# Slot rows shifted by one behind the extra pieces, products without a reader in the routing, and the last down weights by rows

**Trace summary.** One profiled execution on the slowest core, in us unless ns is written; L12 is line 12 of the kernel. 1 busy time (PEld: TensorE's weight loads), 2 busy tenths in 40 slices (PEclk: granted clock), 3 DMA queues, 4 the chain that ended last, 5 costly groups with the idle time before them and its releaser, 6 DMA issues.

```text
span 1658.7 us, 18156 instructions
## 1 busy us (share of the span) xinstructions
PE 1360.0 (82%) x7027; PEld 739.3 (45%) x7027; DVE 670.9 (40%) x979; ACT 365.2 (22%) x655; POOL 36.0 (2%) x73
## 2 busy tenths in 40 slices
PE   4999999999999999987777677587677677777766
PEld 1558898888887787832122122122122122122111
DVE  2426899998998898640010010010010011011101
ACT  2224455455554343311001001001001001001000
POOL 2001002100000000000000000000000000000000
PEclk9989999999999999998898999998898888898899
DMA  9996997566769888989999999999999999999997
GB/s 342 397 375 237 368 349 271 177 236 210 252 229 341 317 326 324 403 364 424 425 424 426 424 425 424 424 426 423 425 425 402 425 425 425 424 424 426 424 412 297
DMA packets 134979, 609.41 MB, mean 367 GB/s; under 512 B 18664, under 2 KB 18664, under 8 KB 87276
## 3 DMA queue, kind: packets, MB, share of 16 engines
q1 hardware_dynamic: 126280, 603.66, 91.4%
q10 hardware_dynamic: 8616, 4.58, 0.9%
HBM read 606.08 MB, written 2.10 MB: 367 GB/s over the span
## 4 chain that ended last, share of the span: by engine, by line
PE 45%; DMA 38%; DVE 8%; issue 3%; ACT 3%; SPq 2%; ACTq 0%; DVEq 0%
DMA arena<-in_w_gate_up 19%; DMA arena<-in_w_up 11%; PE bank L1038 8%; DMA arena<-in_w_ada 7%; PE bank L638 5%; PE bank L640 5%; PE bank L639 5%; PE bank L1074 4%; PE bank L988 3%; PE bank L1092 3%; DVE arena L1546 3%; DMA arena<-in_w_down 2%; DVE w_lo L1534 2%; PE bank L690 2%; SPq L456 2%
## 5 line engine op out<-in xcount | busy, mean ns | idle before, releaser
L1038 PE MATMUL bank<-arena 128*32 128x512 f32 x2048 | 392.3, 706 | 162.6 <-DMA arena<-in_w_gate_up 91.2
L638 PE MATMUL bank<-w_hi,hT_hi 128*128 128x512 f32 (+2 forms) x768 | 284.7, 371 | 11.0 <-DVE arena L1888 4.4
L1038 PEld LDWEIGHTS bank<-arena 128*32 128x32 f32 x2048 | 85.7, 125 | 459.3 <-DMA arena<-in_w_gate_up 166.4
L640 PE MATMUL bank<-w_lo,hT_hi 128*128 128x512 f32 (+2 forms) x768 | 276.0, 359 | 0.0
L639 PE MATMUL bank<-w_hi,hT_lo 128*128 128x512 f32 (+2 forms) x768 | 275.5, 359 | 0.0
L1188 ACT ACTIVATE w_hi<-arena 128x1024 fp32r<-128x1024 f32 (+2 forms) x192 | 180.3, 947 | 218.0 <-PE bank L640 209.2
L1534 DVE TENSOR_TENSOR w_lo<-arena,w_hi 128x1024 fp32r<-128x1024 f32 (+2 forms) x192 | 206.7, 1084 | 19.1 <-ACT w_hi L1188 18.4
L1074 PE MATMUL bank<-arena 128*32 128x512 f32 x896 | 144.7, 698 | 42.0 <-DMA arena<-in_w_down 36.1
L1546 DVE SCALAR_TENSOR_TENSOR arena<-arena,cond 128x1024 f32<-128x1024 f32 x128 | 164.1, 1282 | 15.6 <-DMA arena<-in_w_ada 15.5
L638 PEld LDWEIGHTS bank<-w_hi,hT_hi 128*128 128x128 f32 x768 | 144.8, 189 | 36.2 <-DVE w_lo L1534 15.0
L639 PEld LDWEIGHTS bank<-w_hi,hT_lo 128*128 128x128 f32 x768 | 144.9, 189 | 12.2 <-issue 0.2
(11 more groups left out here) (227 smaller groups left out, 981.1 us busy)
## 6 DMA issues: line engine op xcount, KB each, us to landing
arena<-in_w_gate_up SPq DMA_DIRECT2D x128, 1024.0 KB, 19.7
arena<-in_w_up SPq DMA_DIRECT2D x128, 1024.0 KB, 20.6
arena<-in_w_down SPq DMA_DIRECT2D x128, 1024.0 KB, 19.5
arena<-in_w_ada SPq DMA_DIRECT2D x128, 512.0 KB, 6.0
arena<-in_w_in SPq DMA_DIRECT2D x48, 768.0 KB, 4.6
arena<-in_w_ada SPq DMA_DIRECT2D x32, 1024.0 KB, 9.7
arena<-in_w_in SPq DMA_DIRECT2D x24, 752.0 KB, 6.6
arena<-in_w_out SPq DMA_DIRECT2D x16, 1024.0 KB, 7.3
```

Source lines behind the costliest of these rows:

```text
L638: nc.tensor.matmul(out, hi, w_hi[:, s, cols_], start=start, stop=False)
L640: return nc.tensor.matmul(out, hi, w_lo[:, s, cols_], start=False, stop=stop)
L1038: mm = nc.tensor.matmul(bank[b][e * CAP:(e + 1) * CAP, :], hG[i][c_][:, j, e * CAP:(e + 1) * CAP], slot[:, j * FE:(j + 1) * FE], start=(c_ ...
```

**Starting point.**

- time, median of 3 executions: 1655.44 us (1654.06 to 1656.27)
- the profiled execution's own time: 1660.44 us
- its span: 1658.7 us
- mean granted TensorE clock: 0.935
- PE busy: 1360.0 us (82%)
- DVE busy: 670.9 us (40%)
- ACT busy: 365.2 us (22%)
- HBM read, written: 606.08 MB, 2.10 MB (367 GB/s over the span)
- chain that ended last: PE 45%; DMA 38%; DVE 8%; issue 3%; ACT 3%; SPq 2%

**Task.**

```python
def hier_moe(h, w_group, b_group, w_expert, b_expert, w_gate_up, w_up, w_down):
    ...
    g_logits = (hf @ w_group).astype(jnp.float32) + b_group.astype(jnp.float32)
    g_prob = jax.nn.softmax(g_logits, axis=-1)
    g_idx = jnp.argmax(g_logits, axis=-1)
    ...
    top_p, top_i = lax.top_k(e_prob, EXPERT_TOP_K)
    ...
    for g in range(N_GROUPS):
        a = jnp.einsum('nd,edf->nef', hf, w_gate_up[g])
        u = jnp.einsum('nd,edf->nef', hf, w_up[g])
        act = jax.nn.silu(a) * u * comb[:, g, :, None]
        out = out + jnp.einsum('nef,efd->nd', act, w_down[g])
```

**Modification.** Three things are changed. In the first quad a step from 4 on goes to the row before the one that it took (step 4 to row 0, step 5 to row 1 and so on, written (s + 2) % 3), and steps 4 to 6 wait for the step four before them, no longer three; the later quads use the shifted rows throughout. TensorE makes 8 bf16 products of 128 x 512 whose result nobody reads while it waits for the routing, and 3 more before the first gather. The last quad loads its down weights of steps 8 to 10 as whole rows, like the other quads, and only those of step 11 in four column blocks of 256 KB for each expert; the scatter of a column block follows the block of step 11. The last store is cut in two by tokens.

```diff
--- before.py
+++ after.py
@@ -232,6 +232,7 @@
         landed = [sem(f"landed{i}") for i in range(RING)]
         piece_landed = [[sem(f"piece_landed{r}_{e}") for e in range(QE)] for r in range(ROWS)]
         extra_landed = [sem(f"extra_landed{e}") for e in range(EXTRA)]
+        tail_landed = [sem(f"tail_landed{q}") for q in range(4)]
         ada_landed = [sem(f"ada_landed{i}") for i in range(ADA_RING)]
 
         consts, rstd_ok, qk_pow, ada_zero, staged = map(sem, ("consts", "rstd_ok", "qk_pow", "ada_zero", "staged"))
@@ -344,6 +345,10 @@
 
         def one(i):
             return bass.ds(i, 1)
+
+        def row_of(s, first=False):
+
+            return s if first and s < ROWS else (s + 2) % ROWS
 
         def dense_half(i):
 
@@ -448,30 +453,36 @@
                                  ).then_inc(landed[i % RING], 16)
                     ada_beside(K_OUT // 2 + 8 * u + i)
 
-            def load_piece(quad, s, e, blocks=False):
+            def load_piece(quad, s, e, first=False):
 
                 ex = one(quad * QE + e)
-                slot = piece_slot[s % ROWS][:, e, :]
+                row = row_of(s, first)
+                slot = piece_slot[row][:, e, :]
                 if s < 8:
                     sp.dma_start(slot.rearrange("p (j f) -> p j f", j=4),
                                  (gate_v if s < 4 else up_v)[:, ex, s % 4, :, :].rearrange("p a j f -> p (a j) f")
-                                 ).then_inc(piece_landed[s % ROWS][e], 16)
+                                 ).then_inc(piece_landed[row][e], 16)
                 else:
-                    if blocks:
-                        o = (s - 8) * 512
-                        sp.dma_start(slot.rearrange("p (k d) -> p k d", k=4),
-                                     down_v[:, ex, :, o:o + 512].rearrange("p a k d -> p (a k) d")
-                                     ).then_inc(piece_landed[s % ROWS][e], 16)
-                    else:
-                        sp.dma_start(slot, down_v[:, ex, s - 8, :].rearrange("p a d -> p (a d)")
-                                     ).then_inc(piece_landed[s % ROWS][e], 16)
-
-            def load_quad(m, quad, blocks=False):
-
-                for s in range(STEPS):
+                    sp.dma_start(slot, down_v[:, ex, s - 8, :].rearrange("p a d -> p (a d)")
+                                 ).then_inc(piece_landed[row][e], 16)
+
+            def load_quad(m, quad, steps=STEPS):
+
+                for s in range(steps):
                     for e in range(QE):
                         sp.wait_ge(piece_used, m * PIECES + (QE * (s - ROWS) + e + 1))
-                        load_piece(quad, s, e, blocks)
+                        load_piece(quad, s, e)
+
+            def load_last_quad(m, quad):
+
+                load_quad(m, quad, STEPS - 1)
+                for q in range(4):
+                    for e in range(QE):
+                        if q == 0:
+                            sp.wait_ge(piece_used, m * PIECES + (QE * (STEPS - 1 - ROWS) + e + 1))
+                        sp.dma_start(piece_slot[row_of(STEPS - 1)][:, e, q * 512:(q + 1) * 512],
+                                     down_v[:, one(quad * QE + e), 3, q * 512:(q + 1) * 512].rearrange("p a d -> p (a d)")
+                                     ).then_inc(tail_landed[q], 16)
 
             def load_extra(x):
 
@@ -479,17 +490,17 @@
                              gate_v[:, x, 3, :, :] if x < QE else up_v[:, 0, 0, :, :]).then_inc(extra_landed[x], 16)
 
             sp.wait_ge(t_bank, 8)
-            load_piece(0, 0, 0)
+            load_piece(0, 0, 0, True)
             ada_of(K_MOE - 6)
             ada_of(K_MOE - 5)
-            load_piece(0, 0, 1)
-            load_piece(0, 0, 2)
+            load_piece(0, 0, 1, True)
+            load_piece(0, 0, 2, True)
             ada_of(K_MOE - 4)
-            load_piece(0, 0, 3)
+            load_piece(0, 0, 3, True)
             ada_of(K_MOE - 3)
             for e in range(QE):
                 split_before(K_MOE // 2 + e)
-                load_piece(0, 1, e)
+                load_piece(0, 1, e, True)
                 if e == 1:
                     ada_of(K_MOE - 2)
             ada_of(K_MOE - 1)
@@ -497,7 +508,7 @@
             load_extra(3)
             sp.wait_ge(split_used, CREDIT + K_MOE)
             for e in range(QE):
-                load_piece(0, 2, e)
+                load_piece(0, 2, e, True)
             sp.wait_ge(x1_ok, 8)
             load_extra(4)
             sp.wait_ge(logit_bank, 2)
@@ -507,26 +518,32 @@
             load_extra(2)
             for s in range(ROWS + 1, STEPS):
                 for e in range(1 if s == ROWS + 1 else 0, QE):
-                    sp.wait_ge(piece_used, QE * (s - ROWS) + e + 1)
-                    load_piece(0, s, e)
+                    sp.wait_ge(piece_used, QE * (s - ROWS - (1 if s <= 2 * ROWS else 0)) + e + 1)
+                    load_piece(0, s, e, True)
             with sp.Fori(1, NQ - 1) as quad:
                 load_quad(quad, quad)
-            load_quad(NQ - 1, NQ - 1, blocks=True)
+            load_last_quad(NQ - 1, NQ - 1)
             sp.wait_ge(route_ok, 1)
             over = sp.value_load(flag[0:1, 0:1], min_val=0, max_val=1)
             with sp.If(over > 0):
                 with sp.Fori(1, NPASS) as ps:
                     with sp.Fori(0, NQ - 1) as quad:
                         load_quad(ps * NQ + quad, quad)
-                    load_quad(ps * NQ + (NQ - 1), NQ - 1, blocks=True)
+                    load_last_quad(ps * NQ + (NQ - 1), NQ - 1)
 
                 sp.wait_ge(sc_out, CREDIT + 8 * NQ * NPASS)
                 sp.nop()
             for q in range(4):
 
-                sp.wait_ge(sc_out, CREDIT + 8 * NQ - 2 * (3 - q))
-                sp.dma_start(out_v[:, :, q * 512:(q + 1) * 512], x2[:, :, q * 512:(q + 1) * 512]).then_inc(stored, 16)
-            sp.wait_ge(stored, 16 * 4)
+                if q < 3:
+                    sp.wait_ge(sc_out, CREDIT + 8 * NQ - 2 * (3 - q))
+                    sp.dma_start(out_v[:, :, q * 512:(q + 1) * 512], x2[:, :, q * 512:(q + 1) * 512]).then_inc(stored, 16)
+                else:
+                    for t in range(NT):
+                        sp.wait_ge(sc_out, CREDIT + 8 * NQ - 1 + t)
+                        sp.dma_start(out_v[:, t, q * 512:(q + 1) * 512], x2[:, t, q * 512:(q + 1) * 512]
+                                     ).then_inc(stored, 16)
+            sp.wait_ge(stored, 16 * 5)
 
 
         @block.gpsimd
@@ -931,14 +948,23 @@
             logits(6)
             x1_transposed(7)
             logits(7)
+            pe.wait_ge(consts, 3)
+
+            def without_reader(times):
+
+                for _ in range(times):
+                    nc.tensor.matmul(bank[1][:, :], ones_b[:, :], ones_b[:, 0:1].broadcast_to([P, 512]),
+                                     start=True, stop=True)
+
+            without_reader(8)
             pe.wait_ge(sel_ok, 1)
-            pe.wait_ge(consts, 3)
             nc.tensor.matmul(bank[5][:, 0:NE], tri[:, :], sel[:, 0, :], start=True, stop=True)
             nc.tensor.matmul(bank[5][:, NE:2 * NE], tri[:, :], sel[:, 1, :], start=True, stop=False)
             nc.tensor.matmul(bank[5][:, NE:2 * NE], ones_b[:, :], sel[:, 0, :], start=False, stop=True)
             nc.tensor.matmul(bank[5][:, 2 * NE:3 * NE], ones_b[:, :], sel[:, 0, :], start=True, stop=False)
             nc.tensor.matmul(bank[5][:, 2 * NE:3 * NE], ones_b[:, :], sel[:, 1, :], start=False, stop=True
                              ).then_inc(rank_bank, 1)
+            without_reader(3)
 
             def gather_first():
 
@@ -1019,9 +1045,9 @@
                                                  hot_w[:, t, i * P:(i + 1) * P], ident[:, :])
                 mm.then_inc(g_hotT, 1)
 
-            def wait_piece(m, s, e):
-
-                pe.wait_ge(piece_landed[s % ROWS][e], m * (16 * STEPS // ROWS) + 16 * (s // ROWS + 1))
+            def wait_piece(m, s, e, first=False):
+
+                pe.wait_ge(piece_landed[row_of(s, first)][e], m * (16 * STEPS // ROWS) + 16 * (s // ROWS + 1))
 
             def columns_step(m, i, s0, b, c_, extra):
 
@@ -1031,10 +1057,10 @@
                         x = {ROWS: e, ROWS + 1: EXTRA - 1 if e == 0 else None}.get(s) if extra else None
                         if j == 0 and x is not None:
                             pe.wait_ge(extra_landed[x], 16)
-                            pe.sem_inc(piece_landed[s % ROWS][e], 16)
+                            pe.sem_inc(piece_landed[row_of(s)][e], 16)
                         elif j == 0:
-                            wait_piece(m, s, e)
-                        slot = extra_slot[x] if x is not None else piece_slot[s % ROWS][:, e, :]
+                            wait_piece(m, s, e, extra)
+                        slot = extra_slot[x] if x is not None else piece_slot[row_of(s, extra)][:, e, :]
                         mm = nc.tensor.matmul(bank[b][e * CAP:(e + 1) * CAP, :], hG[i][c_][:, j, e * CAP:(e + 1) * CAP],
```

(67 more changed lines are left out.)

**Predicted.** Transfers were taken to bound the kernel from the first expert step, TensorE waiting for weights. The terms 4.9 + 0.3 + 1.8 + 1.0 + 4.4 + 0.5 gave about 13 us: 1642.6 us, between 1639.0 and 1648.0.

**Outcome.** New time over old: 0.9976, so close to no change.

The changed kernel takes 1653.28 us (median of 12 executions, 1649.34 to 1659.52), the kernel before 1657.15 us (median of 12, 1654.06 to 1663.57). The ratio is 0.9976, with a 95% interval of 0.9964 to 0.9987: faster by about 4 us, where 13 were forecast.

The account below looks back on a forecast made before the run.

Parts of the forecast that it names:

- the products without a reader: Ahead of the first gather: they raise TensorE's clock and free row 0 earlier, adding at most 0.3 us.
- the new end: Last quad and last store: faster loads, less work behind the last landing and a halved store, 7.7 us in sum.
- no later stretch leaves the transfers short: After the first quad: nearly all of the 4.9 us of idle time won there reaches the end.
- The shift of the rows: First quad, 720 to 730 us: loads issued once row 0 is free remove 4.9 us of idle transfer time.
- the three pieces issued at the release of row 0: First quad: 3.1 MB or 7.4 us of transfer, enough to reach the next release.
- The clock of the first gather: First gather: eight matmuls go from 5.16 to 3.4 us, row 0 free at about 720.8 us; at most 0.3 us.
- The transfers ended: Last quad: rows at 424 rather than 400 GB/s save 1.8 us; early stores no longer competing, about 1 us.
- Behind the last landing: End: down products fall from 5.32 to about 0.9 us, the 3.70 us of scatter stays; 4.4 us won.
- halving the last store: Last store, at the end of the kernel: cutting it in two gives 0.5 us.
- The way to a slower kernel: Last step at half clock plus a later slot wait: 1659 us; chance of slower 0.02.
- Half clock in the last step: Last step: TensorE alternates short blocks and scatters, piling some 12 us behind the last landing instead of 9.
- a later slot wait: After the first quad: a wait for a slot gives the early gain back, part of the 1659 us case.

**Why the prediction was only partly right.**

Forecast were 13 us and 1642.6 us; measured were about 4 us and 1653.3 us (ratio 0.9976). The direction was right, the size was not. Of the 9 us between the two, the products without a reader account for about 5 (forecast +0.3, alone -4.6) and the new end for about 4 (forecast 7.7, alone 3.6). What follows is read from eight traces: of the two kernels, and of six variants that have one part of the change alone, or the whole change with no products, with five, or with eleven cut to 32 columns.

**The main cause: the products without a reader cost about 5 us, where I gave them a gain of 0.3.** With the products left out, the changed kernel goes from 1653.28 to 1647.86 us, a ratio to the kernel before of 0.9941. Added alone to the kernel before, they make it slower, 1.0027 (1.0014 to 1.0040). Their work is harmless: it fills idle time of TensorE during the routing, and cut from 512 to 32 columns they left the changed kernel as slow (ratio 0.9980). Their number is not: with five in place of eleven the ratio was 0.9939, as good as with none. They stand ahead of the loop over the expert groups and move its instructions. Behind the jump back, TensorE gets its instructions in parts: counted from the landing of the last up weights, a first part at about 6.7 us and a second at 12.0 to 12.6 us, in all eight traces, each 1.3 to 1.9 us behind a transfer of 16 KB on the instruction queue. Without the products the first part reaches over 13 matmuls and transposes of the gather, and the wait for the second is 0.7 to 1.3 us. With eleven it ends behind 3 matmuls, and TensorE stands still for 3.99 us and then runs five matmuls at a mean granted clock of 0.57. At the first turn of the loop the down products then begin 25.8 us after that landing (20.8 in the kernel before, 21.3 in the changed kernel without the products), the next load is issued at 31.1 us (24.4 and 27.2), and the transfers, which bound the experts, miss 4.8 us (382 against 423 GB/s over 50 us). The step that failed was the sentence that no later stretch leaves the transfers short. I read it from the rates of the kernel before. They show the first turn full, but at the second one they already fell to 405 GB/s from 1240 to 1290 us, some 2.4 us of transfer. I did not ask how much slack the turns had, nor what the change does to the place of later instructions.

**The shift of the rows: right in mechanism, and in size within the noise.** I said that the transfers stand empty in the first quad because the next load waits for the second gate step though a row is free, worth 4.9 us. With the shift alone the kernel took 1651.88 us, ratio 0.9964 (0.9952 to 0.9977), 5.5 us faster than the kernel before in the same series (1657.35), and between two kernels that both have the new end and no products it gave 5.9 us (1653.78 to 1647.86). The stretch without transfers (0 GB/s from 726 to 728 us before) is full in the changed kernel. One step was too hopeful: that the three pieces issued at the release of row 0 keep the queue busy. With the shift alone 2.5 us of transfer are still missing between 720 and 724 us, as the slow first gather (6.76 us) brought the release too late, and the experts' part of that trace is only 3.3 us shorter than before.

**The clock of the first gather: right in sign, wrong in size, and forecast from a lucky trace.** I said that the products raise the clock of the first gather, from 5.16 us for its eight matmuls to about 3.4 us, and that this adds at most 0.3 us. With eleven full products they took 4.86 and 4.70 us; in the changed kernel the mean granted clock over them was 0.75. With none, with five, or with eleven of 32 columns they took 5.16 to 6.76 us (six traces, the kernel before the fastest of them, at 0.70; with the shift alone 0.53). With the rows shifted this is worth more than I gave it: in the changed kernel without the products 1.7 us of transfer were missing in the first quad, and next to none with them. It is lost, and more, at the turn of the loop.

**The end: half of the forecast.** I summed 7.7 us. With the new end alone the kernel took 1653.78 us, ratio 0.9983 (0.9972 to 0.9993), and from the landing of the last up weights to the end its trace shows 4.8 us less than before. Three terms were mis-sized, here by the changed kernel's trace. The transfers ended 2.1 us sooner instead of 2.8 (40.2 us against 42.3 from the last up weights to the last down weights). Behind the last landing the work of TensorE and VectorE shrank by 3.6 us instead of 4.4 (6.1 against 9.7 us): a column block and its scatter take TensorE 2.91 us (0.99 and 1.92), longer than the 2.6 us from one landing of 1 MB to the next in the kernel before (1645.44 - 1642.86), so that it falls behind. And halving the last store saved nothing. From VectorE's last addition to the end it is 4.4 us in the changed kernel, not 3.6, so that it cost 0.8 us there instead of saving 0.5: the queue needed 1.5 us to issue the first half and took up the second 0.7 us after its data were ready. The five traces with a halved store have 3.6 to 4.4 us for this stretch, the three with a whole one 3.6 to 3.7, so that 0.8 us is the worst case.

**The way to a slower kernel** that I named had two halves. Half clock in the last step was not met: the eight matmuls of the last two scatters took the same 3.70 us as before. The other half, a later slot wait that gives the early gain back, did come, with 4.8 us at the first turn. I had given it no place and no cause, and the cause, the stall behind the jump, was none of my terms.

The parts add up: 5.5 us for the rows and 3.6 for the end make 9.1, less 4.6 for the products leaves 4.5, against 3.9 measured for the whole.

**What to carry to other kernels.**

Instructions put ahead of a loop move the loop's own; where a loop turns while other engines are close to starving, read the "issue" idle time behind the jump (idle time in which the engine waits for nothing that the profile shows) in the trace after as well as before, and compare how many instructions stand between the two stalls. A gain in a stretch bound by transfers reaches the end only while every later turn gives its buffers back in time, so measure that slack (here the first down product 21 to 22 us after the last up weights, and the next load 24 to 28 us after them, were nearly harmless; 25.6 and 30.9 were not). Change one thing at a time when the parts are worth a few microseconds each: the two that helped hid the one that hurt.

**What the runs showed that I had not expected.**

- The second stall behind the jump was 3.99 us both with 11 products of 512 columns and with 11 of 32, and the count of matmuls and transposes ahead of it was 13, 8 and 3 for none, 5 and 11 products: it moves by about one for each. Two blocks of instructions of 16 KB come at each turn, and in all eight traces TensorE goes on 1.8 to 1.9 us behind the end of the first and 1.3 to 1.5 us behind the end of the second at the first turn. That it waits for just these blocks is inferred from these times and from the places, as the profile names no releaser for the stalls; what sets the start of the second transfer is not shown.
- At the second turn, near 1250 us, the changed kernel had the same pattern (stalls of 1.76 and 3.73 us), but the transfers lost no more than in the kernel before (404 and 405 GB/s from 1240 to 1290 us). There the gather of the kernel before ran in part at half clock (8 matmuls in 5.39 us, mean granted clock 0.67), which costs time as well. Without the products it was 411 GB/s. With eleven cut to 32 columns it was 386, so the second turn can lose as much as the first.
- The stretch ahead of the experts varies by 5 us: the mark of their part stands between 698.7 and 703.7 us in all eight traces, though the program up to there is the same. Two spans must not be compared whole for changes of this size.
